# Expert strips of 1024, 1024, 1024 and 512 columns in place of four of 896, in a two-layer decoder trunk

## The chip, the cores and the metric

The kernel runs on one core of a Trainium2 chip. The metric is the device time of one launch in microseconds (us), the median of the runs. All of the model's weights come from HBM once per launch.

## The reference

A trunk of two layers over 256 positions of width 1024, all in float32. Layer 0 mixes with two groups of attention heads and has a dense gated layer (2816 wide). Layer 1 mixes with a gated linear recurrence and has eight experts of width 3584, of which each position takes its best two:

```python
logits = h @ router                       # 256 x 8
top_vals, top_idx = top_k(logits, 2)
gates = softmax(top_vals)
combine = sum(one_hot(top_idx, 8) * gates[..., None], axis=-2)
for e in range(8):
    y = y + combine[:, e:e+1] * ((silu(h @ w_gate[e]) * (h @ w_up[e])) @ w_down[e])
```

Gate and up are 1024 x 3584 each, down is 3584 x 1024. The change touches only this part.

## The kernel before, in words

The engines run side by side, each with its own list of work, and hold each other by semaphores. The stages come in the order of the reference: layer 0, layer 1's recurrence, the routing, and then the experts, which take about the last 1050 us.

**Products in three parts.** To keep float32's precision with the faster fp32r products, every weight is split into a high part (ScalarE, a copy that rounds, line 1269) and a low part (VectorE, the difference, line 1744). `three` (lines 478 to 480) then issues three products for each block: high by high, high by low, low by high.

**One expert.** For each expert 128 slots of tokens are gathered into `XE` (tile `xt`), transposed, with high and low parts. The expert's 3584 inner columns are cut into `STRIPS` = 4 strips of `FS` = 896. A strip has 12 steps, each of them one chunk of weights:

- steps 0 to 7, gate and up in turn: 256 rows of 896 columns, held as 128 x 1792. A chunk gives 12 products of 448 columns into `gate_up_bank` (tile `work`), one bank for each kind and half.
- steps 8 to 11, down of the strip before: 256 rows of 1024 columns (the last of them 128 rows, since a strip has 7 blocks of 128). Each block gives 6 products of 512 columns into `ybank` (tile `acc`).

In step 7 ScalarE applies silu to the gate banks (line 1317) and behind it VectorE multiplies by the up banks (line 1845), both into `hidden`. TensorE waits for that (`hidden_ready`) before step 0 of the next strip, which writes the same banks. After step 0 TensorE transposes `hidden` into two spare banks, seven blocks of 128 (`hidden_T`, line 861). ScalarE takes their high part (`hidden_high`, line 1309, in its step 1), VectorE their low part (`hidden_low`, line 1833, in its step 2), and the down steps of the strip use them as the stationary side.

Two things lie between the steps. In strip 1 the last expert's result is scattered back to the tokens (line 899, after steps 3 and 5). In strip 2 the next expert's tokens are gathered (`XN` by `sel`, line 825, after step 3, placed by ScalarE, line 1339, and VectorE, line 1868), and after step 6 `selT` and the slots' gates are made (lines 830, 834) in the banks that this placing frees.

**Order and buffers.** The steps of expert i, strip g, run 0 to 7 and then the down steps of strip g - 1; strip 0 carries the down steps of the last strip of expert i - 1. The first expert's strip 0 has no down steps; after the last expert's strip 3 its own down steps follow bare. Experts 1 to 6 are a hardware loop of three passes of two.

SyncE issues one transfer per chunk into a ring of six raw slots (`RAW`), as soon as VectorE has split the chunk six places earlier. ScalarE splits a chunk five places ahead of TensorE (`AHEAD`), into a ring of six pairs of high and low (`hi_lo`, `hi_lo_e`), as soon as TensorE has used up the chunk six places earlier. VectorE follows ScalarE. The low parts of the first five chunks of all are made by GpSimd (line 1005), while VectorE works out the routing (lines 1752 to 1806).

Of the kernel before, what the change touches and what calls it, by code (L numbers as in the profile page):

```python
# [11 lines left out]
ALU = mybir.AluOpType  # L12
# [102 lines left out]
def trunk(nc, x, positions, norm_mix, norm_ffn, w_in_ab, fgate_bias, w_out_ab, w_in_c, lower_bounds,  # L115
# [80 lines left out]
    with ExitStack() as ctx:  # L196
# [45 lines left out]
        hidden = sb("hidden", [P, FS])  # L242
# [101 lines left out]
        def chunk_of(g, s, first, last):  # L344

            if first and g == 0:
                return s
            if last and g == STRIPS:
                return STEPS * g - (STEPS - GU) + s - GU
            return STEPS * g - (STEPS - GU) + s  # L350

        def width_of(s):
            if s < GU:
                return 2 * FS
            return min(2 * D, (BLOCKS - 2 * (s - GU)) * D)

# [28 lines left out]
        USE_Y, USE_X, USE_SEL, USE_LAST_Y = 2, 5, 6, 9  # L385

# [42 lines left out]
        def _(pe):  # L429
# [416 lines left out]
            def item(i, par, first, last):  # L846
# [8 lines left out]
                def hidden_T(g):  # L855
                    u = transposed_use(g, first)
                    pe.wait_ge(sem("hidden_ready"), i * (2 * STRIPS) + 2 * g)
                    for b, blocks in enumerate((range(0, 4), range(4, BLOCKS))):
                        ps = claim_spare(b, u)
                        for f in blocks:  # L860
                            tr = nc.tensor.transpose(ps[:, P * (f % 4):P * (f % 4) + P], hidden[:, P * f:P * f + P], ident)  # L861
                        tr.then_inc(sem(f"spare_full{b}"), 1)

                def gate_up(g, s, c):
                    kc, kind = divmod(s, 2)
                    w = [v[:, 0:2 * FS].rearrange("p (k n) -> p k n", k=2) for v in ready(c)]
                    if s == 0:
                        wait_some(pe, sem("hidden_ready"), i * (2 * STRIPS) + 2 * g)
                    for half in range(2):
                        for k in range(2):  # L870
                            x_ = [XE[:, par, m, 2 * kc + k, :] for m in range(2)]
                            mm = three(gate_up_bank[kind][half][:, 0:HALF], x_, [v[:, k, HALF * half:HALF * half + HALF] for v in w],
                                       kc == k == 0, kc == 3 and k == 1)
                        if kc == 3 and half == 0:
                            mm.then_inc(sem("half_full"), 1)
                    mm.then_inc(sem("chunk_used"), 1)

                def down(g, s, c):
                    strip, d = (g - 1) % STRIPS, s - GU
                    blocks = range(2 * d, min(2 * d + 2, BLOCKS))  # L880
# [3 lines left out]
                    if d in (0, 2):  # L884
                        pe.wait_ge(*spare_free(d // 2, i, transposed_use(g, first)))
                    for f in blocks:
                        for col in range(2):
                            h_ = [HTE[:, m, P * f:P * f + P] for m in range(2)]
                            mm = three(ybank[col][:, :], h_, [v[:, f - 2 * d, 512 * col:512 * col + 512] for v in w],
                                       strip == 0 and f == 0, strip == STRIPS - 1 and f == BLOCKS - 1)  # L890
                            if strip == STRIPS - 1 and f == BLOCKS - 1 and col == 0:
                                mm.then_inc(sem("first_columns"), 1)
                    mm.then_inc(sem("chunk_used"), 1)
# [43 lines left out]
        def _(sp):  # L937
# [14 lines left out]
            def items(p):  # L952
                def item(i, e, first, last):
                    for g, s in steps_of(first, last):
                        c = chunk_of(g, s, first, last)
                        sp.wait_ge(sem("split_lo"), i * PER_EXPERT + (N0 + c - RAW + 1))
                        dst = raw[:, raw_slot(c), 0:width_of(s)]
                        if s < GU:
                            kc, kind = divmod(s, 2)
                            w = (w_gate_moe, w_up_moe)[kind][0][e]  # L960
                            src = w[256 * kc:256 * kc + 256, FS * g:FS * g + FS].rearrange("(k p) n -> p k n", p=P)
                            dst = dst.rearrange("p (k n) -> p k n", n=FS)
                        else:
                            r0 = FS * ((g - 1) % STRIPS) + 2 * P * (s - GU)
                            w = w_down_moe[0][e if g > 0 else e - 1]
                            src = w[r0:r0 + P * (width_of(s) // D), :].rearrange("(k p) n -> p k n", p=P)
                            dst = dst.rearrange("p (k n) -> p k n", n=D)
# [16 lines left out]
        def _(pool):  # L984
# [17 lines left out]
            for c in range(AHEAD):  # L1002
                pool.wait_ge(sem("split_hi"), N0 + c + 1)
                high_, low_ = ring_slot(c)
                nc.gpsimd.tensor_tensor(low_[:, 0:2 * FS], raw[:, raw_slot(c), 0:2 * FS], high_[:, 0:2 * FS].bitcast(F32),
                                        ALU.subtract).then_inc(sem("split_lo"), 1)
        @block.scalar
        def _(act):
# [256 lines left out]
            def high_e(i, c, width, *free):  # L1265

                act.wait_ge(*landed(i, c))
                act.wait_ge(*free)
                nc.scalar.activation(ring_slot(c)[0][:, 0:width], raw[:, raw_slot(c), 0:width], ACT.Copy).then_inc(sem("split_hi"), 1)  # L1269

            def pass_start(p, which):
                for c in which:
# [6 lines left out]
                    high_e(NE * p, c, 2 * FS, *free)  # L1279
# [19 lines left out]
            def item(i, par, first, last):  # L1299
# [6 lines left out]
                def hidden_high(g):  # L1306
                    for b, w in enumerate((4 * P, FS - 4 * P)):
                        ps = there(b, transposed_use(g, first))
                        nc.scalar.activation(HTE[:, 0, 512 * b:512 * b + w], ps[:, 0:w], ACT.Copy).then_inc(sem("hidden_high"), 1)

                def silu(g, c):
                    for half in range(2):
                        if half == 0:
                            act.wait_ge(sem("half_full"), i * (2 * STRIPS) + (2 * g + 1))
                        else:
                            act.wait_ge(*consumed(i, c - 1))
                        nc.scalar.activation(hidden[:, HALF * half:HALF * half + HALF], gate_up_bank[0][half][:, 0:HALF],
                                             ACT.Silu).then_inc(sem("hidden_silu"), 1)
# [10 lines left out]
                for g, s in steps_of(first, last):  # L1329
                    if s == 1 and not (first and g == 0) or (last and (g, s) == (STRIPS, GU)):  # L1330
                        hidden_high(g)
                    if s == 7:
                        silu(g, chunk_of(g, s, first, last))
                    if (g, s) == (1, 0) and not first:
                        scaled(1 - par, i, chunk_of(0, STEPS - 1, first, last))
# [8 lines left out]
                    if (g, s) in ahead:  # L1344
# [5 lines left out]
                        high_e(i, c, width_of(ahead[g, s][1]), *free)  # L1350
                if last:
                    scaled(par, i + 1, chunk_of(STRIPS, STEPS - 1, first, last))
# [16 lines left out]
        def _(dve):  # L1369
# [370 lines left out]
            def low_e(i, c, width):  # L1740
# [3 lines left out]
                nc.vector.tensor_tensor(low_[:, 0:width], raw[:, raw_slot(c), 0:width], high_[:, 0:width].bitcast(F32),  # L1744
# [82 lines left out]
            def item(i, par, first, last):  # L1827
                ahead = ahead_of(first, last)

                def hidden_low(g):  # L1830
                    for b, w in enumerate((4 * P, FS - 4 * P)):
                        dve.wait_ge(sem("hidden_high"), i * (2 * STRIPS) + (2 * (g - 1) + 1 + b))
                        nc.vector.tensor_tensor(HTE[:, 1, 512 * b:512 * b + w], spare[b][:, 0:w],
                                                HTE[:, 0, 512 * b:512 * b + w].bitcast(F32), ALU.subtract)\
                            .then_inc(sem(f"spare_free{b}"), 1)

                def gated_up(g, c):
                    for half in range(2):
                        dve.wait_ge(sem("hidden_silu"), i * (2 * STRIPS) + (2 * g + 1 + half))
                        if half == 0:  # L1840
                            dve.wait_ge(sem("half_full"), i * (2 * STRIPS) + (2 * g + 2))
                        else:
                            dve.wait_ge(*consumed(i, c))
                        at = slice(HALF * half, HALF * half + HALF)
                        nc.vector.tensor_tensor(hidden[:, at], hidden[:, at], gate_up_bank[1][half][:, 0:HALF],
                                                ALU.mult).then_inc(sem("hidden_ready"), 1)
# [7 lines left out]
                for g, s in steps_of(first, last):  # L1854
                    if s == 2 and not (first and g == 0) or (last and (g, s) == (STRIPS, GU)):
                        hidden_low(g)
                    if s == GU and g < STRIPS:
                        gated_up(g, chunk_of(g, GU - 1, first, last))
                    if first and (g, s) == (1, 0):
                        gated_up(0, chunk_of(0, GU - 1, first, last))  # L1860
# [14 lines left out]
                    if (g, s) in ahead:  # L1875
                        low_e(i, chunk_of(*ahead[g, s], first, last), width_of(ahead[g, s][1]))
# [6 lines left out]
            def items(p):  # L1883
                if p:
                    for c in range(AHEAD):
                        low_e(NE * p, c, 2 * FS)
# [36 lines left out]
```

## Time and profile before

| | |
|---|---|
| time, median of 3 runs | 1638.68 us (1636.95 to 1639.34) |
| time of the profiled execution | 1636.6 us |
| its span, first to last instruction | 1634.6 us |
| mean granted clock of TensorE | 0.974 |
| TensorE products busy | 1521.5 us, 93% |
| VectorE busy | 1170.2 us, 72% |
| ScalarE busy | 983.5 us, 60% |
| GpSimd busy | 29.2 us, 2% |
| DMA | 430.66 MB, mean 263 GB/s |

Products are pipelined: a matmul's own duration (some 0.36 to 0.39 us) overlaps the next, and the distance between two starts is what it costs. In the chain of work that ended last, a product's piece is that distance. "work" and "acc" are PSUM banks, "hi_lo" and "hi_lo_e" the two halves of the split ring.

### The profile page before, as it was taken

Reading aid. Unit: us, or ns where it says so; the run is one execution under the profiler, and the core shown is the slowest. Engines: PE = TensorE matmul, PEld = TensorE weight load, DVE = VectorE, ACT = ScalarE, POOL = GpSimd, SP = SyncE. Lnnn points to the kernel's source line nnn. Section 1 sums busy time; section 2 is a strip of 40 time slices with the busy share of each in tenths; the row PEclk is TensorE's granted clock in tenths of the full one; section 3 lists DMA queues with packets and bytes.
Section 4 is the critical chain, followed back from the end, with each engine's and each line's share of the span. In section 5 each row is a group of like instructions: output and inputs, shape, how many; then the busy total and the mean of one; then the engine's idle time right before and its main releaser. Section 6 shows DMA issues by size and latency. Waiting matters only on the chain.

```text
span 1634.6 us, 21091 instructions
## 1 busy us (share of the span) xinstructions
PE 1521.5 (93%) x8031; PEld 1320.8 (81%) x8031; DVE 1170.2 (72%) x1091; ACT 983.5 (60%) x889; POOL 29.2 (2%) x17
## 2 busy tenths in 40 slices
PE   4988899997999489999999989999989999999996
PEld 4776788876987389888888878898878889888884
DVE  5564555444665558888788868788878888888873
ACT  4454543444344357776776666677667677677663
POOL 1000000000000500000000000000000000000000
PEclk9999999998999699999999999999999999999998
DMA  8431365552443369999999889999998999999981
GB/s 298 127 125 64 107 217 191 181 195 88 148 134 113 113 205 358 327 381 331 328 371 339 318 324 335 322 370 352 314 362 317 315 349 373 342 324 373 339 323 48
DMA packets 149933, 430.66 MB, mean 263 GB/s; under 512 B 10633, under 2 KB 33466, under 8 KB 149818
## 3 DMA queue, kind: packets, MB, share of 16 engines
q1 hardware_dynamic: 146896, 426.80, 73.7%
q10 hardware_dynamic: 2930, 2.39, 0.5%
q8 instruction: 72, 1.18, 0.3%
q14 instruction: 35, 0.29, 0.1%
HBM read 428.11 MB, written 1.05 MB: 263 GB/s over the span
## 4 chain that ended last, share of the span: by engine, by line
PE 86%; DVE 6%; ACT 4%; issue 3%; ACTq 1%; DVEq 0%
PE work L478 17%; PE work L479 17%; PE work L480 17%; PE acc L478 8%; PE acc L479 8%; PE acc L480 8%; PE acc L825 2%; PE acc L899 2%; PE acc L861 2%; ACT hi_lo L1269 1%; DVE hi_lo L326 1%; ACT hi_lo L320 1%; PE acc L737 1%; PE work L579 1%; DVE xt L1868 1%
## 5 line engine op out<-in xcount | busy, mean ns | idle before, releaser
L1744 DVE TENSOR_TENSOR hi_lo<-raw,hi_lo 128x1792 fp32r<-128x1792 f32 (+1 forms) x189 | 362.9, 1937 | 152.1 <-ACT hi_lo L1269 151.6
L1269 ACT ACTIVATE hi_lo_e<-raw 128x1792 fp32r<-128x1792 f32 (+1 forms) x192 | 340.4, 1774 | 131.3 <-PE work L480 67.7
L1744 DVE TENSOR_TENSOR hi_lo_e<-raw,hi_lo_e 128x1792 fp32r<-128x1792 f32 (+2 forms) x190 | 394.7, 2106 | 26.3 <-ACT hi_lo_e L1269 25.5
L1269 ACT ACTIVATE hi_lo<-raw 128x1792 fp32r<-128x1792 f32 (+1 forms) x192 | 310.9, 1632 | 87.7 <-PE work L480 57.3
L478 PE MATMUL work<-hi_lo,xt 128*128 128x448 f32 (+1 forms) x788 | 304.2, 386 | 11.4 <-issue 4.5
L480 PE MATMUL work<-hi_lo,xt 128*128 128x448 f32 (+1 forms) x788 | 295.1, 374 | 0.0
L479 PE MATMUL work<-hi_lo,xt 128*128 128x448 f32 (+1 forms) x788 | 294.9, 374 | 0.0
L326 DVE TENSOR_TENSOR hi_lo<-raw,hi_lo 128x2048 fp32r<-128x2048 f32 x69 | 157.8, 2291 | 137.5 <-ACT hi_lo L320 137.4
L320 ACT ACTIVATE hi_lo<-raw 128x2048 fp32r<-128x2048 f32 x69 | 131.6, 1912 | 120.4 <-PE work L480 61.3
L478 PE MATMUL work<-hi_lo_e,xt 128*128 128x448 f32 x508 | 190.0, 374 | 0.0
L479 PE MATMUL work<-hi_lo_e,xt 128*128 128x448 f32 x508 | 186.4, 367 | 0.0
L480 PE MATMUL work<-hi_lo_e,xt 128*128 128x448 f32 x508 | 186.2, 366 | 0.0
L478 PEld LDWEIGHTS work<-hi_lo,xt 128*128 128x128 f32 x788 | 148.5, 188 | 34.9 <-issue 15.2
L479 PEld LDWEIGHTS work<-hi_lo,xt 128*128 128x128 f32 x788 | 148.6, 189 | 21.2 <-issue 3.3
L480 PEld LDWEIGHTS work<-hi_lo,xt 128*128 128x128 f32 x788 | 148.4, 188 | 18.8
L478 PE MATMUL acc<-hi_lo,hT 128*128 128x512 f32 x278 | 109.6, 394 | 5.8 <-DVE hT L1581 4.6
L479 PE MATMUL acc<-hi_lo,hT 128*128 128x512 f32 x278 | 109.2, 393 | 0.0
L480 PE MATMUL acc<-hi_lo,hT 128*128 128x512 f32 x278 | 109.1, 393 | 0.0
L480 PEld LDWEIGHTS work<-hi_lo_e,xt 128*128 128x128 f32 x508 | 96.0, 189 | 7.8
L478 PEld LDWEIGHTS work<-hi_lo_e,xt 128*128 128x128 f32 x508 | 96.3, 189 | 7.2
L479 PEld LDWEIGHTS work<-hi_lo_e,xt 128*128 128x128 f32 x508 | 96.3, 190 | 6.9
L479 PE MATMUL acc<-hi_lo_e,hT 128*128 128x512 f32 x258 | 100.5, 390 | 0.0
(263 smaller groups left out, 1916.8 us busy)
## 6 DMA issues: line engine op xcount, KB each, us to landing
raw<-in_w_gate_moe SPq DMA_DIRECT2D x128, 896.0 KB, 6.2
raw<-in_w_up_moe SPq DMA_DIRECT2D x128, 896.0 KB, 6.3
raw<-in_w_down_moe SPq DMA_DIRECT2D x96, 1024.0 KB, 7.0
raw<-in_w_in_c SPq DMA_DIRECT2D x32, 512.0 KB, 4.4
raw<-in_w_down_moe SPq DMA_DIRECT2D x32, 512.0 KB, 6.2
raw<-in_w_in_ab SPq DMA_DIRECT2D x24, 512.0 KB, 9.3
raw<-in_w_gate_ffn SPq DMA_DIRECT2D x22, 512.0 KB, 4.0
raw<-in_w_up_ffn SPq DMA_DIRECT2D x22, 512.0 KB, 5.1
```

What stands on the lines that cost most here:

```text
L320: nc.scalar.activation(parts_of(key)[0], raw[:, n % RAW, :], ACT.Copy).then_inc(sem("split_hi"), 1)
L326: tensor_tensor(parts_of(key)[1], raw[:, n % RAW, :], parts_of(key)[0].bitcast(F32), ALU.subtract).then_inc(sem("split_lo"), 1)
L478: nc.tensor.matmul(out, sh, mh, start=start, stop=False, skip_group_check=True)
L479: nc.tensor.matmul(out, sh, ml, start=False, stop=False, skip_group_check=True)
L480: return nc.tensor.matmul(out, sl, mh, start=False, stop=stop, skip_group_check=True)
L579: last = nc.tensor.matmul(ps[0:NE, 0:SEQ], narrow[:, m, k, :], v[:, k, :], start=(k == m == 0 and v is HTH), stop=(k == KD - 1 and m == 1 ...
L737: last = nc.tensor.matmul(ps[CHUNK * m:CHUNK * m + CHUNK, CHUNK * u:CHUNK * u + CHUNK], kk[:, h, s0:s0 + CHUNK], qq[:, h, s0:s0 + CHUNK], ...
L825: last = nc.tensor.matmul(ps[:, P * k:P * k + P], XN[:, t, kk:kk + P], sel[:, t, :], start=(t == 0), stop=(t == T - 1))
L861: tr = nc.tensor.transpose(ps[:, P * (f % 4):P * (f % 4) + P], hidden[:, P * f:P * f + P], ident)
L899: nc.tensor.matmul(ps[:, :], selT[:, p_, P * t:P * t + P], ye[:, 512 * col:512 * col + 512], start=True, stop=True).then_inc(sem(f"spare_f ...
L1269: nc.scalar.activation(ring_slot(c)[0][:, 0:width], raw[:, raw_slot(c), 0:width], ACT.Copy).then_inc(sem("split_hi"), 1)
L1744: nc.vector.tensor_tensor(low_[:, 0:width], raw[:, raw_slot(c), 0:width], high_[:, 0:width].bitcast(F32), ALU.subtract).then_inc(sem("spli ...
```

## The change

The four strips of an expert are 1024, 1024, 1024 and 512 columns wide. Every chunk of weights is now 128 x 2048:

- A strip of 1024 has 8 chunks of gate and up (256 rows of 1024 columns) with 12 products of 512 columns each, and 4 of down.
- The strip of 512 has 4 chunks of gate and up (512 rows of 512 columns, four blocks of 128 rows in a chunk), again 12 products of 512 columns, and 2 of down. Its silu and gating work on two halves of 256 columns of one bank.
- `GU` stays 8 as the number of the first down step, `PER_EXPERT` goes from 48 to 42 chunks.
- `hidden` is transposed 4 + 4 blocks at a time (2 + 2 for the strip of 512) instead of 4 + 3.
- Strip 0 now carries the 2 down chunks of the last expert's strip of 512, strips 1 to 3 carry 4 each.
- GpSimd's, ScalarE's and VectorE's splits all work on 2048 columns. The scatter and the gather stay after the same steps.

```diff
-FS = 896
-STRIPS = FFE // FS
-HALF = FS // 2
-BLOCKS = FS // P
+STRIP = (1024, 1024, 1024, 512)
+STRIPS = len(STRIP)
+STRIP_AT = tuple(sum(STRIP[:g]) for g in range(STRIPS))
+K_EACH = tuple(CHUNK_F // w for w in STRIP)
+GATE_UP = tuple(2 * KD // k for k in K_EACH)
+DOWN = tuple(w // (2 * P) for w in STRIP)
 RING = 2 * SPLIT
-GU = 8
-STEPS = 12
-PER_EXPERT = STRIPS * STEPS
+GU = max(GATE_UP)
+PER_EXPERT = sum(GATE_UP) + sum(DOWN)
...
-            steps = [(g, s) for g in range(STRIPS) for s in range(STEPS) if not (first and g == 0 and s >= GU)]
-            return steps + [(STRIPS, s) for s in range(GU, STEPS)] if last else steps
+            steps = []
+            for g in range(STRIPS):
+                steps += [(g, s) for s in range(GATE_UP[g])]
+                if not (first and g == 0):
+                    steps += [(g, GU + d) for d in range(DOWN[g - 1])]
+            return steps + [(STRIPS, GU + d) for d in range(DOWN[-1])] if last else steps
...
+        def half_of(g, kind, half):
+
+            w = STRIP[g] // 2
+            at = slice(w * half, w * half + w)
+            return at, gate_up_bank[kind][half][:, :] if w == 512 else gate_up_bank[kind][0][:, at]
...
-                    for b, blocks in enumerate((range(0, 4), range(4, BLOCKS))):
+                    n = DOWN[g - 1]
+                    for b in range(2):
                         ps = claim_spare(b, u)
-                        for f in blocks:
-                            tr = nc.tensor.transpose(ps[:, P * (f % 4):P * (f % 4) + P], hidden[:, P * f:P * f + P], ident)
+                        for f in range(n):
+                            at = P * (n * b + f)
+                            tr = nc.tensor.transpose(ps[:, P * f:P * f + P], hidden[:, at:at + P], ident)
...
-                    for half in range(2):
-                        for k in range(2):
-                            x_ = [XE[:, par, m, 2 * kc + k, :] for m in range(2)]
-                            mm = three(gate_up_bank[kind][half][:, 0:HALF], x_, [v[:, k, HALF * half:HALF * half + HALF] for v in w],
-                                       kc == k == 0, kc == 3 and k == 1)
+                    for half in range(halves):
+                        for k in range(ke):
+                            x_ = [XE[:, par, m, ke * kc + k, :] for m in range(2)]
+                            mm = three(gate_up_bank[kind][half][:, :], x_, [v[:, k, 512 * half:512 * half + 512] for v in w],
+                                       kc == k == 0, ke * kc + k == KD - 1)
...
-                nc.gpsimd.tensor_tensor(low_[:, 0:2 * FS], raw[:, raw_slot(c), 0:2 * FS], high_[:, 0:2 * FS].bitcast(F32),
+                nc.gpsimd.tensor_tensor(low_, raw[:, raw_slot(c), :], high_.bitcast(F32),
                                         ALU.subtract).then_inc(sem("split_lo"), 1)
```

## Rows read from the trace of the kernel before

**Rows 1.** The page, the chain that ended last, share by engine.
```profile
PE 86%; DVE 6%; ACT 4%; issue 3%; ACTq 1%; DVEq 0%
```

**Rows 2.** One expert, gather to gather: busy time by engine, clock, DMA share, GB/s.
```profile
core 0: us, PE busy (x) PEld busy (x) DVE busy (x) ACT busy (x) POOL busy (x), PEclk, DMA share, GB/s
...
771.40:898.95 127.55, 127.23 (x629) 112.20 (x628) 107.50 (x75) 91.15 (x69) 0.00 (x0) 1.00 0.96 346
```

**Rows 3.** The table of waits, 700 to 1600 us: total us, times, longest.
```profile
ACT hi_lo_e L1269 <- PE work L480: 58.8, 104, 1.7
...
PEld acc L830 <- DVE xt L1868: 3.2, 7, 0.5
...
PE acc L834 <- DVE xt L1868: 1.6, 7, 0.3
```

**Rows 4.** The chain that ended last in order of time: start us, us, what.
```profile
701.16 0.20 PE work L478
...
718.19 0.23 PE acc L478
...
727.72 0.20 PE work L478
```

**Rows 5.** TensorE's timeline in the dense layer: start us, us, instruction.
```profile
247.82 0.39 PE L478 MATMUL work<-hi_lo,xt 128*128 128x512 f32 x1
...
253.03 0.39 PE L480 MATMUL work<-hi_lo,xt 128*128 128x512 f32 x1
```

**Rows 6.** Instructions by form, 700 to 1600 us: busy us, mean ns.
```profile
L1744 DVE TENSOR_TENSOR hi_lo<-raw,hi_lo 128x1792 fp32r<-128x1792 f32 x111 | 223.0, 2024 | 101.8 <-ACT hi_lo L1269 101.8
...
L1269 ACT ACTIVATE hi_lo_e<-raw 128x1792 fp32r<-128x1792 f32 x109 | 186.0, 1706 | 79.0 <-PE acc L480 55.2 <-PE work L480 23.2
...
L1744 DVE TENSOR_TENSOR hi_lo_e<-raw,hi_lo_e 128x2048 fp32r<-128x2048 f32 x57 | 128.8, 2286 | 1.5 <-ACT hi_lo_e L1269 1.4
L1269 ACT ACTIVATE hi_lo_e<-raw 128x2048 fp32r<-128x2048 f32 x58 | 111.3, 1919 | 36.6 <-PE work L480 35.6 <-PE acc L480 0.8
...
L1845 DVE TENSOR_TENSOR hidden<-hidden,work 128x448 f32<-128x448 f32 x56 | 32.1, 615 | 0.0
...
L1317 ACT ACTIVATE hidden<-work 128x448 f32<-128x448 f32 x56 | 30.6, 546 | 34.9 <-PE work L480 34.6
```

**Rows 7.** The timeline of VectorE and GpSimd during the routing.
```profile
543.46 3.99 POOL L1005 TENSOR_TENSOR hi_lo<-raw,hi_lo 128x1792 fp32r<-128x1792 f32 x1 [150.17 <-ACT hi_lo L1269]
...
547.22 2.39 DVE L1752 TENSOR_TENSOR XN<-XN,gain_row 128x2048 f32<-128x2048 f32 x1
548.00 9.42 POOL L1005 TENSOR_TENSOR hi_lo<-raw,hi_lo 128x1792 fp32r<-128x1792 f32 x2 [0.55 <-ACT hi_lo L1269]
...
557.38 7.87 POOL L1005 TENSOR_TENSOR hi_lo_e<-raw,hi_lo_e 128x1792 fp32r<-128x1792 f32 x2
557.49 3.87 DVE L1765 TENSOR_TENSOR route<-route 128x2 f32<-128x2 f32 x1
...
561.63 3.65 DVE L1768 TENSOR_SCALAR route<-route 128x2 f32<-128x2 f32 x1 [0.27 <-ACT route L1285]
```

**Rows 8.** The timeline of ScalarE and VectorE, placing the next expert's tokens.
```profile
904.99 1.92 ACT L1269 ACTIVATE hi_lo<-raw 128x2048 fp32r<-128x2048 f32 x1 [1.83 <-PE work L480]
...
909.14 1.28 DVE L1868 TENSOR_TENSOR xt<-acc,xt 128x512 fp32r<-128x512 f32 x2
```

**Rows 9.** VectorE's timeline, the gating of a strip.
```profile
719.90 1.14 DVE L1845 TENSOR_TENSOR hidden<-hidden,work 128x448 f32<-128x448 f32 x2
```

**Rows 10.** The chain in order of time, after the last strip's products.
```profile
1604.73 0.61 ACT hT L1309
...
1605.36 0.70 DVE hT L1833
```

**Rows 11.** Transfers into the raw ring, issues from 775 to 900 us.
```profile
DMA to landing us min/median/max: 4.9/6.7/8.0
```

**Rows 12.** DMA rate in 40 slices of 0 to 60 us, chunks of 2 KB rows.
```profile
GB/s 0 142 368 398 392 362 369 355 356 298 211 351 353 354 396 382 386 391 386 384 388 388 386 300 18 0 0 31 265 378 25 23 227 376 85 113 340 246 0 82
```

More of the change, by code:

```diff
@@ L241, in trunk @@
         logits = sel[0:NE, :, :].rearrange("p t q -> p (t q)")
-        hidden = sb("hidden", [P, FS])
+        hidden = sb("hidden", [P, max(STRIP)])
         HTH, HTL = (xt[:, 2048 * m:2048 * m + 2048].rearrange("p (k q) -> p k q", k=KD) for m in range(2))
@@ L344, in chunk_of @@
         def chunk_of(g, s, first, last):
+            before = sum(GATE_UP[:g]) + sum(DOWN[h - 1] for h in range(g)) - DOWN[-1]
             if first and g == 0:
                 return s
[L348 to L355, printed above, removed]
+            if last and g == STRIPS or s < GU:
+                return before + s % GU
+            return before + GATE_UP[g] + s - GU
         def ring_slot(c):
@@ L879, in down @@
                     strip, d = (g - 1) % STRIPS, s - GU
-                    blocks = range(2 * d, min(2 * d + 2, BLOCKS))
+                    n = DOWN[strip]
+                    blocks = range(2 * d, 2 * d + 2)
                     w = [v.rearrange("p (f n) -> p f n", n=D) for v in ready(c)]
@@ L889, in down @@
                             mm = three(ybank[col][:, :], h_, [v[:, f - 2 * d, 512 * col:512 * col + 512] for v in w],
-                                       strip == 0 and f == 0, strip == STRIPS - 1 and f == BLOCKS - 1)
-                            if strip == STRIPS - 1 and f == BLOCKS - 1 and col == 0:
+                                       strip == 0 and f == 0, strip == STRIPS - 1 and f == 2 * n - 1)
+                            if strip == STRIPS - 1 and f == 2 * n - 1 and col == 0:
                                 mm.then_inc(sem("first_columns"), 1)
@@ L1263, in _, with high_e @@
             evacuate_T("hgrn_out", gain["hgrn_out"], range(KD // 4, KD // 2))
-            def high_e(i, c, width, *free):
+            def high_e(i, c, *free):
                 act.wait_ge(*landed(i, c))
                 act.wait_ge(*free)
-                nc.scalar.activation(ring_slot(c)[0][:, 0:width], raw[:, raw_slot(c), 0:width], ACT.Copy).then_inc(sem("split_hi"), 1)
+                nc.scalar.activation(ring_slot(c)[0], raw[:, raw_slot(c), :], ACT.Copy).then_inc(sem("split_hi"), 1)
             def pass_start(p, which):
@@ L1278, in pass_start @@
                         free = (sem("acc_full"), 8)
-                    high_e(NE * p, c, 2 * FS, *free)
+                    high_e(NE * p, c, *free)
             norm(3, (sem("acc_free"), 11), (sem("acc_free"), 12))
@@ L1306, in hidden_high @@
                 def hidden_high(g):
-                    for b, w in enumerate((4 * P, FS - 4 * P)):
+                    w = P * DOWN[g - 1]
+                    for b in range(2):
                         ps = there(b, transposed_use(g, first))
-                        nc.scalar.activation(HTE[:, 0, 512 * b:512 * b + w], ps[:, 0:w], ACT.Copy).then_inc(sem("hidden_high"), 1)
+                        nc.scalar.activation(HTE[:, 0, w * b:w * b + w], ps[:, 0:w], ACT.Copy).then_inc(sem("hidden_high"), 1)
                 def silu(g, c):
                     for half in range(2):
-                        if half == 0:
-                            act.wait_ge(sem("half_full"), i * (2 * STRIPS) + (2 * g + 1))
+                        if half == 0 and STRIP[g] > 512:
+                            act.wait_ge(sem("half_full"), i * (2 * (STRIPS - 1)) + (2 * g + 1))
                         else:
                             act.wait_ge(*consumed(i, c - 1))
-                        nc.scalar.activation(hidden[:, HALF * half:HALF * half + HALF], gate_up_bank[0][half][:, 0:HALF],
-                                             ACT.Silu).then_inc(sem("hidden_silu"), 1)
+                        at, ps = half_of(g, 0, half)
+                        nc.scalar.activation(hidden[:, at], ps, ACT.Silu).then_inc(sem("hidden_silu"), 1)
                 def scaled(p_, experts, c):
@@ L1331, in item @@
                         hidden_high(g)
-                    if s == 7:
+                    if g < STRIPS and s == GATE_UP[g] - 1:
                         silu(g, chunk_of(g, s, first, last))
                     if (g, s) == (1, 0) and not first:
-                        scaled(1 - par, i, chunk_of(0, STEPS - 1, first, last))
+                        scaled(1 - par, i, chunk_of(0, GU + DOWN[-1] - 1, first, last))
                     if (g, s) == (2, 5):
@@ L1349, in item @@
                             free = consumed(i, c - RING)
-                        high_e(i, c, width_of(ahead[g, s][1]), *free)
+                        high_e(i, c, *free)
                 if last:
-                    scaled(par, i + 1, chunk_of(STRIPS, STEPS - 1, first, last))
+                    scaled(par, i + 1, chunk_of(STRIPS, GU + DOWN[-1] - 1, first, last))
             def items(p):
@@ L1738, in _, with low_e @@
             residual([(sem("acc_full"), n + 5) for n in range(4)])
-            def low_e(i, c, width):
+            def low_e(i, c):
                 dve.wait_ge(sem("split_hi"), i * PER_EXPERT + (N0 + c + 1))
                 high_, low_ = ring_slot(c)
-                nc.vector.tensor_tensor(low_[:, 0:width], raw[:, raw_slot(c), 0:width], high_[:, 0:width].bitcast(F32),
+                nc.vector.tensor_tensor(low_, raw[:, raw_slot(c), :], high_.bitcast(F32),
                                         ALU.subtract).then_inc(sem("split_lo"), 1)
@@ L1830, in hidden_low @@
                 def hidden_low(g):
[L1831 removed]
+                    w = P * DOWN[g - 1]
+                    for b in range(2):
                         dve.wait_ge(sem("hidden_high"), i * (2 * STRIPS) + (2 * (g - 1) + 1 + b))
[L1833 to L1834 removed]
+                        nc.vector.tensor_tensor(HTE[:, 1, w * b:w * b + w], spare[b][:, 0:w],
+                                                HTE[:, 0, w * b:w * b + w].bitcast(F32), ALU.subtract)\
                             .then_inc(sem(f"spare_free{b}"), 1)
@@ L1857, in item @@
                     if s == GU and g < STRIPS:
-                        gated_up(g, chunk_of(g, GU - 1, first, last))
+                        gated_up(g, chunk_of(g, GATE_UP[g] - 1, first, last))
                     if first and (g, s) == (1, 0):
-                        gated_up(0, chunk_of(0, GU - 1, first, last))
+                        gated_up(0, chunk_of(0, GATE_UP[0] - 1, first, last))
                     if g == 1 and s in (4, 6) and not first:
@@ L1875, in item @@
                     if (g, s) in ahead:
-                        low_e(i, chunk_of(*ahead[g, s], first, last), width_of(ahead[g, s][1]))
+                        low_e(i, chunk_of(*ahead[g, s], first, last))
                 if last:
```

36 lines of the change are left out of this document (18 added, 18 removed).

## The prediction

> **What bounds the kernel now.** I began with the chain of work that ended last. TensorE holds 86% of it, VectorE and ScalarE 10% between them [rows 1]. Only the experts are edited, so I then took one steady expert by itself, from one gather of tokens to the next: 127.55 us, TensorE busy for 127.23 of them, VectorE for 107.50, ScalarE for 91.15, granted clock 1.00, DMA engines 96% busy at 346 GB/s [rows 2]. TensorE and DMA are both nearly full, so which one leads is the question. The table of waits answers it. ScalarE, first to touch a landed chunk, waits for TensorE to give back a slot of the ring (58.8 us in the largest group), and no wait for a transfer is listed [rows 3]. Data lie ready before their slot does. So TensorE's issue pace sets the stage, and a microsecond less of products is a microsecond less of kernel.
>
> **The products.** The pace is the distance between starts, as the products overlap. In the chain, 84 products of 448 columns start from 701.16 to 718.19, 0.2027 us each. The 42 of 512 columns behind them run from 718.19 to 727.72, 0.2269 us each [rows 4]. At 2.4 GHz (clock 1.00) the columns alone take 0.1867 and 0.2133, so a product costs 16 and 13.6 ns beside its columns. Does the longer form cost the same where gate and up run, with `xt` stationary and `work` as target? The dense layer has that very form: 24 of them start from 247.82 to 253.03, 5.21/23 = 0.2265 us each [rows 5]. I take 0.2269. An expert has 4 strips x 8 chunks x 12 = 384 products of 448 for gate and up now. After the change it has 28 chunks x 12 = 336 of 512, the same 172,032 columns. That is 384 x 0.2027 = 77.85 us against 336 x 0.2269 = 76.24 us: 1.61 us an expert, 12.9 us for eight. The low bound of the gain: if a 512-column gate product kept the 16 ns of the short one, it would take 0.2294, the gain would be 0.78 an expert, 6.2 in all. The high bound, with the dense layer's 0.2265: 13.9.
>
> The down products (28 blocks x 6 = 168 an expert, all of 512 columns), the 28 transposes, the gather and the scatter stay in number and size: nothing.
>
> The Trainium skill, "TensorE: Matmul & The Clock Gate", section "Back-to-back issue gap", puts an isolated warm product at its columns over 2.4 GHz plus 2.5 ns, 189 and 216 ns for our two widths. By it the two versions of an expert would differ by 0.1 us and the whole change by 1 us. The rows above are 14 and 11 ns over that rule.
>
> **The splits.** ScalarE's split of a chunk goes from 1.70 to 1.92 us, VectorE's from 2.02 to 2.29, the gating product takes 0.615 for 448 columns [rows 6]. Per expert there are 42 full chunks where there were 32 of 1792, 12 of 2048 and 4 of 1024 columns: the same 86,016 columns and six fixed costs fewer. A chunk takes TensorE 12 x 0.2269 = 2.72 us instead of 2.43, against VectorE's 2.29 instead of 2.02. The cover is as good as before. Nothing on the path.
>
> **Ahead of the experts.** GpSimd splits the first five chunks while VectorE works out the routing, and the rows show them getting into each other's way: VectorE's two-column operation at 557.49 lasts 3.87 us and the one at 561.63 lasts 3.65, both ending where a GpSimd split ends [rows 7]. These are on the chain. The five splits grow from about 3.93 us to 3.93 x 2048/1792 = 4.49. The first starts 0.2 later (ScalarE's longer split before it) and ends at 548.2. The `XN` product, 2.39 us from 547.22, then has to wait for it, and the second GpSimd split waits for that product: it begins near 550.5 instead of 549.6. Four splits of 4.49 end at 568.5 instead of 565.3. All of the routing behind, the gather and the first expert come 3.2 us later. Bounds: 0, if VectorE's small operations got between the splits, and 3.4.
>
> The first strip of the first expert has no down products to cover its gating. Its chain of two ScalarE splits, two silus, a VectorE split and two gatings grows by some 0.2 + 0.2 + 0.15 + 0.25 + 0.15 = 0.95 us [rows 6], TensorE's two chunks beside it by 0.58: a loss of 0.4 (bounds 0 and 1).
>
> **Inside an expert, where waits go.** Three places.
> (a) The gather of the next expert's tokens. `selT` and the gate are transposed after step 6 of strip 2 and need the banks that VectorE's `xt` operations free. ScalarE's split starts when step 4 is consumed, at 904.99, and VectorE frees the second bank at 909.14 + 1.28 = 910.42, 5.43 us later [rows 8]. TensorE needs 2 x 2.43 = 4.87 us for steps 5 and 6 now, and waits: 3.2 us of the weight load and 1.6 us of the product over seven experts [rows 3]. Both splits in this chain are already 2048 wide, so it does not grow, while TensorE's two steps grow to 5.45. The wait closes. I take 2.5 us of gain, between 1.6 and 4.8.
> (b) The next strip's first gate product overwrites the banks, so it waits for the gating. Now the gating ends at 719.90 + 1.14 = 721.04, 2.85 us after the last up product at 718.19 [rows 4, 9], and four down chunks (9.5 us) cover it. After the change strip 0 has only the two down chunks of the 512 strip behind it, 24 x 0.2269 = 5.45 us. The chain grows by at most 0.82 (two silus 0.16, two splits 0.48, two gatings 0.18 [rows 6]) and starts 0.29 earlier relative to the end: about 3.4 us after it. 2.0 us remain, nothing lost. What stands behind such a wait is everything on TensorE.
> (c) Strip 3 has four chunks of gate and up, of which three (8.2 us) cover the transposed `hidden` of strip 2. ScalarE evacuates it after the transposes and VectorE after its split of the following chunk: the first bank is free some 0.9 + 1.2 + 1.9 + 2.3 + 0.7 = 7.0 us after step 0, and down begins 0.9 + 8.2 = 9.1 us after it. Nothing lost.
>
> **The end.** The last strip's hidden is transposed bare: four transposes, 0.61 us on ScalarE, 0.70 on VectorE before the first down product [rows 10]. Halves of 256 columns instead of 512 make that two transposes, about 0.38 and 0.41: 0.8 less (bounds 0.4 and 1.0).
>
> **The transfers.** SyncE's issues carry 1 MB each, 42 instead of 48 an expert, the same 44.04 MB. They must come at 44.04/125.9 = 350 GB/s instead of 345. They land 4.9 to 8.0 us after issue [rows 11]. The deadline is long: a raw slot is free when VectorE has split its chunk, about 4.5 us after TensorE gave back the ring slot, and the new chunk is wanted six chunks (16.3 us) after that giving-back, so 11.8 us remain. Rows of 2 KB, which the 512 strip has, ran at 382 to 396 GB/s in the first stage [rows 12]. Hidden. The loop's two jumps back stay.
>
> **The sum.** -12.9 - 2.5 - 0.8 + 3.2 + 0.4 = -12.6. The profiled execution took 1636.6 us (span 1634.6 and 2.0 around it), so 1624.0 beside it. The median of the runs, 1638.7, lies 2.1 above it, so I forecast 1626.
>
> **The rivals.** First, the long product costs 16 ns too: gain 6.7 us less, 1632.5. Rows 5 speak against it, in the same form. Second, the width buys nothing (the page's rule, worked out here as a surplus that is almost equal and small for both widths): -1.0 - 3.3 + 3.6 leaves 1638, no change. Two measured paces stand against it. Third, on the other side, the thin cover of strip 0: VectorE is two splits behind when the gating's turn comes, so it ends 3.4 + 4.6 = 8.0 us after the last up product, 2.5 over the cover, seven times: +17.8, giving 1644. It decides from 1.8 us of stall, a gating 7.25 us after the end. For it speaks that VectorE is busy for 84% of an expert [rows 2]; against it that it idles before nearly every split now, and that its share falls. Fourth, DMA: 346 GB/s at 96% busy is little headroom. Below 345 GB/s the change loses; at 340 an expert takes 129.5 us and the kernel 1654. Against it stand the 7 of 11.8 us that a transfer uses, and the faster rates of rows 12.
>
> **How the numbers follow.** A change of 0.2%, 3.3 us, is about what a measurement of this kernel can tell from none. Chances: the forecast (1621 to 1631) 0.76, the first rival 0.07, the second 0.02, the third 0.05, the fourth 0.05, something unseen 0.05. Faster: 0.76 + 0.07 and some of the unseen and of the milder ends of the third, 0.88. Same 0.05, slower 0.07. The bounds of the terms together (gain of products 6.2 to 13.9, gather 1.6 to 4.8, end 0.4 to 1.0, losses 0 to 4.4) reach from 1619 to 1635. The range is 1619 to 1633.
>
> **What would show it.** Gate and up products 0.227 us apart; an expert of about 125.5 us between gathers; GpSimd's splits at 4.5 us and the first expert product 3 us later; the `xt` waits gone; gating some 3.4 us after the last up product and no gap before step 0 of strip 1; ScalarE still waiting for TensorE. Wrong would be: a gap before step 0 of strip 1 or before the down steps of strip 3, ScalarE waiting for transfers, or gate products at 0.229 and more.

## The result: 1617.2 us against 1639.0, more than was forecast

The changed kernel takes 1617.2 us (median, 1613.9 to 1618.7), the kernel before, measured beside it, 1639.0. The ratio is 0.9866, 95% interval 0.9849 to 0.9884, a gain of 21.8 us. I had forecast faster, 1626 us, with a range of 1619 to 1633. The direction held, the size did not: the time lies below the range.

The profiled execution of the changed kernel took 1613.9 us, its span is 1612.1. Its chain by engine, as against [rows 1]:

```profile
PE 88%; DVE 5%; ACT 4%; issue 2%; ACTq 1%; DVEq 0%
```

"issue", time in which nothing shown is waited for, fell from 3% to 2%. One steady expert, gather to gather (the columns are those of [rows 2]), and one line of the table of waits (650 to 1560 us), which answers to the first of [rows 3]:

```profile
779.58:905.04 125.46, 125.46 (x580) 103.22 (x580) 107.03 (x69) 90.27 (x63) 0.00 (x0) 1.00 0.97 351
```

```profile
ACT hi_lo_e L1280 <- PE work L487: 54.5, 95, 1.0
```

An expert takes 125.46 us instead of 127.55, TensorE is busy for all of it, and ScalarE still waits for TensorE. DMA moves 351 GB/s instead of 346 and is in nobody's way. The chain in order of time, steps 1 to 7 of a strip 0 and the down chunks behind them:

```profile
831.64 0.23 PE work L485
...
850.73 0.23 PE acc L485
...
856.17 0.23 PE work L485
```

84 gate and up products of 512 columns take 850.73 - 831.64 = 19.09 us, 0.2273 each with the slower first one after the transposes. That is the pace that the down products had [rows 4].

So an expert of the steady kind behaved. These two differ by 2.09 us and the means of all steady experts by 2.01 (127.49 and 125.48), eight times 16 at most, and the losses forecast ahead of the experts were there too. The rest had to come from elsewhere. Where shows when the gathers are laid side by side. These are gathers in the chain (start us, us), the two around the loop's first jump back, first of the kernel before, then of the changed one:

```profile
898.95 3.57 PE acc L825 x32
1033.64 3.57 PE acc L825 x32
```

```profile
905.04 3.57 PE acc L832 x32
...
1033.24 3.57 PE acc L832 x32
```

An expert that holds a jump back took 1033.64 - 898.95 = 134.69 us before and takes 128.20 now. At the second jump it is 134.12 and 127.96. Over a steady expert the two jumps cost 7.2 + 6.6 = 13.8 us before and 2.7 + 2.5 = 5.2 now. That is 8.6 us which my sum did not have. The chain at the first jump, before:

```profile
952.97 2.23 issue
955.20 0.46 PE work L478
...
957.89 2.77 issue
960.66 1.75 PE acc L861 x7
962.42 0.37 PE work L478
```

and after:

```profile
955.50 0.90 issue
956.40 0.49 PE work L485
...
959.18 0.23 PE work L487
959.41 0.44 PE acc L870 x4
959.85 0.23 PE work L485
```

Before there are two stalls, one ahead of step 0 and one between step 0 and the transposes of `hidden`. The second leaves TensorE at the lower clock for a while: products 0.37 us apart, seven transposes in 1.75 us that take 0.77 elsewhere, and a mean granted clock of 0.53 from 960.66 to 963.86. After, only the first stall is left (953.53 to 956.40 between starts). There the chain runs through a split of VectorE that ends at 955.48, which is why only 0.90 us count as "issue"; that split is for a chunk several steps later, and TensorE cannot have waited for it.

### The profile page after: what moved, and what is told of

The parts are those of the page before. It is cut to its first block, busy times and chain, and to the rows that moved or that the text cites. A ratio compares the mean times of both kernels' runs of the same rounds, so it can differ in the third digit from the quotient of the medians.

```text
span 1612.1 us, 19990 instructions
## 1 busy us (share of the span) xinstructions
PE 1505.3 (93%) x7647; PEld 1247.7 (77%) x7647; DVE 1168.1 (72%) x1043; ACT 975.6 (61%) x841; POOL 32.4 (2%) x17
## 4 chain that ended last, share of the span: by engine, by line
PE 88%; DVE 5%; ACT 4%; issue 2%; ACTq 1%; DVEq 0%
PE work L485 18%; PE work L487 18%; PE work L486 18%; PE acc L485 8%; PE acc L486 8%; PE acc L487 8%; PE acc L832 2%; PE acc L910 2%; PE acc L870 2%; DVE hi_lo L327 1%; ACT hi_lo L321 1%; PE acc L744 1%; PE work L586 1%; DVE xt L1416 1%; ACT hi_lo L1280 0%
## 5 line engine op out<-in xcount | busy, mean ns | idle before, releaser
L1756 DVE TENSOR_TENSOR hi_lo<-raw,hi_lo 128x2048 fp32r<-128x2048 f32 x165 | 378.0, 2291 | 125.7 <-ACT hi_lo L1280 124.7
L1756 DVE TENSOR_TENSOR hi_lo_e<-raw,hi_lo_e 128x2048 fp32r<-128x2048 f32 x166 | 376.2, 2287 | 32.8 <-ACT hi_lo_e L1280 32.0
L1280 ACT ACTIVATE hi_lo<-raw 128x2048 fp32r<-128x2048 f32 x168 | 322.1, 1919 | 117.0 <-PE work L487 69.1
L1280 ACT ACTIVATE hi_lo_e<-raw 128x2048 fp32r<-128x2048 f32 x168 | 322.4, 1920 | 91.1 <-PE work L487 60.0
L485 PE MATMUL work<-hi_lo,xt 128*128 128x512 f32 x664 | 268.2, 404 | 7.0 <-DVE hidden L1858 4.4
L487 PE MATMUL work<-hi_lo,xt 128*128 128x512 f32 x664 | 259.6, 391 | 0.0
L486 PE MATMUL work<-hi_lo,xt 128*128 128x512 f32 x664 | 259.3, 391 | 0.0
L327 DVE TENSOR_TENSOR hi_lo<-raw,hi_lo 128x2048 fp32r<-128x2048 f32 x69 | 157.8, 2291 | 138.7 <-ACT hi_lo L321 138.6
L321 ACT ACTIVATE hi_lo<-raw 128x2048 fp32r<-128x2048 f32 x69 | 131.6, 1912 | 120.9 <-PE work L487 63.0
L485 PE MATMUL work<-hi_lo_e,xt 128*128 128x512 f32 x504 | 199.9, 397 | 4.6 <-DVE hi_lo L1756 4.6
L487 PE MATMUL work<-hi_lo_e,xt 128*128 128x512 f32 x504 | 196.6, 390 | 0.0
L486 PE MATMUL work<-hi_lo_e,xt 128*128 128x512 f32 x504 | 196.4, 390 | 0.0
L485 PEld LDWEIGHTS work<-hi_lo,xt 128*128 128x128 f32 x664 | 125.0, 188 | 36.3 <-issue 10.2
L485 PE MATMUL acc<-hi_lo,hT 128*128 128x512 f32 x368 | 144.0, 391 | 4.6 <-DVE hT L1593 4.6
L486 PEld LDWEIGHTS work<-hi_lo,xt 128*128 128x128 f32 x664 | 125.1, 188 | 28.1 <-issue 3.3
L487 PEld LDWEIGHTS work<-hi_lo,xt 128*128 128x128 f32 x664 | 125.1, 188 | 26.7
L486 PE MATMUL acc<-hi_lo,hT 128*128 128x512 f32 x368 | 143.8, 391 | 0.0
L487 PE MATMUL acc<-hi_lo,hT 128*128 128x512 f32 x368 | 143.6, 390 | 0.0
L485 PEld LDWEIGHTS work<-hi_lo_e,xt 128*128 128x128 f32 x504 | 94.7, 188 | 23.9 <-issue 5.5
L487 PEld LDWEIGHTS work<-hi_lo_e,xt 128*128 128x128 f32 x504 | 94.6, 188 | 20.1
L486 PEld LDWEIGHTS work<-hi_lo_e,xt 128*128 128x128 f32 x504 | 94.8, 188 | 18.5
L485 PEld LDWEIGHTS acc<-hi_lo,hT 128*128 128x128 f32 x368 | 69.5, 189 | 19.3 <-DVE hi_lo L327 4.9
```

The source lines that it names most:

```text
L321: nc.scalar.activation(parts_of(key)[0], raw[:, n % RAW, :], ACT.Copy).then_inc(sem("split_hi"), 1)
L327: tensor_tensor(parts_of(key)[1], raw[:, n % RAW, :], parts_of(key)[0].bitcast(F32), ALU.subtract).then_inc(sem("split_lo"), 1)
L485: nc.tensor.matmul(out, sh, mh, start=start, stop=False, skip_group_check=True)
L486: nc.tensor.matmul(out, sh, ml, start=False, stop=False, skip_group_check=True)
L487: return nc.tensor.matmul(out, sl, mh, start=False, stop=stop, skip_group_check=True)
L1280: nc.scalar.activation(ring_slot(c)[0], raw[:, raw_slot(c), :], ACT.Copy).then_inc(sem("split_hi"), 1)
```

## The experiments

**What took the second stall away?** Theory A: it is a wait for TensorE's instructions. By this theory they are fetched in blocks, after a jump back only what the first block still holds past the loop's head is at hand, and the next block comes later. The changed kernel has 27 products and transposes fewer ahead of the head, two instructions each (a weight load and a product), so the head lies elsewhere in its block. Theory B: after a jump another engine is late with something that the transposes need, and the new strips cover it.

The tool is a block of instructions that do nothing, put where TensorE waits for its inputs anyway:

```diff
+            for _ in range(64):
+                pe.sem_inc(sem("pad"), 1)
             pe.wait_ge(sem("consts_in"), 16)
```

> The kernel before, with 64 increments of an otherwise unused semaphore at the head of TensorE's program, where TensorE waits for its inputs anyway. They do no work and only push everything behind them 64 instructions further along in memory. Theory A (the second stall after each jump back of the expert loop comes from where the loop's head lies in the fetched blocks of instructions; the head is moved past a block's edge here): the stalls ahead of the transposes of hidden, 3.1 and 2.7 us with their slow clock behind them, vanish; the two experts behind a jump take some 130.2 us instead of 134.7 and 134.1, and the kernel about 1630.5. Theory B (the stall is another engine's lateness after the jump, which the new strips cover): nothing moves, 1639.

Measured 1631.4 us, ratio to the kernel before 0.9959 (0.9944 to 0.9973), 6.7 us. The second stall is gone: step 0 runs straight into the transposes, and the experts behind a jump take 132.1 and 132.0 us. The two experts gained less than was expected, 132 us instead of 130.2, since the lower clock still followed the one stall here (granted clock 0.54 from 958.3 to 961.7 us): products and transposes together cost 1.6 us more at either jump. 64 instructions of no work make the kernel before faster. Theory B cannot give that.

```diff
+            for _ in range(54):
+                pe.sem_inc(sem("pad"), 1)
```

> The changed kernel with 54 such increments ahead of TensorE's program, which puts the loop's head back to about where it lies in the kernel before (the first expert has 27 products and transposes fewer, two instructions each). Theory A: the second stall comes back at both jumps, experts behind a jump at about 132.5 us instead of 128.1, the kernel at about 1626, which is what was forecast for the change. Theory B: nothing moves, 1617.

Measured 1621.4 us, ratio 0.9911 (0.9894 to 0.9927), against 0.9866 without them. The same trick, aimed the other way, takes a good 7 of the 21.8 us back by the two ratios, 4 by the two medians, and 6.8 by the two experts. The stall stands again ahead of the transposes, 1.1 us of "issue" at the first jump and 2.5 at the second, and the two experts take 130.7 and 132.3 us. The place came out as expected, the size did not: 132.5 us for each and 1626 for the kernel had been expected.

```diff
+            for _ in range(16):
+                pe.sem_inc(sem("pad"), 1)
```

> The kernel before with 16 unused semaphore increments at the head of TensorE's program instead of 64: the loop's head moves towards a block's edge and not past it. Theory A (the stall falls where the fetched block of instructions ends): a product is two instructions, so the second stall after a jump moves 8 products earlier, from between the 12 products of step 0 and the transposes into step 0, after its 4th product; it lasts at least as long, and the time is that of the kernel before or up to 3 us more. Theory B (another engine is late at that point of the order of work): the stall stays ahead of the transposes.

The sharpest of the three. The chain of this kernel at the first jump:

```profile
954.36 2.32 issue
956.68 0.46 PE work L478
957.14 0.20 PE work L479
957.34 0.20 PE work L480
957.54 0.20 PE work L478
957.74 4.44 issue
962.18 0.74 PE work L479
962.92 0.37 PE work L480
```

Four products of step 0, then the stall, inside a chunk whose data and banks TensorE already uses. No semaphore stands there. It moved by exactly 16 instructions, and it grew to 4.4 us (5.4 at the second jump). The time was 1642.9 us, ratio 1.0031 (1.0015 to 1.0046), some 5 us more, where up to 3 had been expected.

The DMA records of the same traces bear it out. They keep the transfers that carry instructions apart: one queue moves blocks of 16,384 bytes, 72 of them in the kernel before. While a loop body runs straight on, one starts roughly every 25 us. Behind the first jump of the kernel before three come close together, at 952.42, 958.24 and 962.03 us. The first is through at 953.48, and the first stall ends at 955.20. The second is through at 959.22, and the second stall ends at 960.66. In the traces of both kernels and of the three with idle instructions there are sixteen gaps of over 1 us between two starts of TensorE from 640 to 1560 us, all behind a jump, and each ends 1.4 to 1.8 us after such a block is through. In the changed kernel a second block comes too (959.13 to 960.16), but TensorE still has instructions at hand and does not stop. With 16 idle instructions the second block came no earlier behind step 0's first product (2.98 us, against 3.04 without them), and eight products fewer were at hand to bridge it, so the stall grew by 1.7 us; at the second jump the block also came later, 4.2 us behind that product instead of 2.4. Theory A stands, and by the same timing the first stall is a wait for instructions as well.

**The change without that luck.** Both kernels with the loop written out on TensorE, SyncE, ScalarE and VectorE:

```diff
-                with pe.Fori(0, NE // 2 - 1) as m:
+                for m in range(NE // 2 - 1):
```

> The kernel before with the expert loop written out on all engines, six experts in line, so that no engine jumps back. Theory A and B alike: both stalls of each jump go, all experts at 127.5 us, 13.8 us less than before, about 1625. If instructions cannot be fetched fast enough in a straight line, stalls would appear elsewhere and it would gain less.

> The changed kernel with the expert loop written out on all engines. By the periods of its experts 5.2 us less than the changed kernel, about 1612. Against the kernel before with its loop written out this gives the change without any luck of the fetch: by the forecast's sum 12.6 us, by experts of 125.5 against 127.5 us and the other terms some 13.

Measured 1623.7 us (ratio 0.9920, 0.9904 to 0.9937) and 1609.8 us (0.9834, 0.9817 to 0.9850). All experts are now alike, 127.47 us in the one and 125.46 in the other, and from 640 to 1560 us no gap of over 1 us is left between two starts of TensorE. Between the two kernels stand 0.0086 x 1637 = 14.1 us, give or take 4 by the two intervals. That is the change by its own merit, near the forecast's 12.6; seven experts of 2.01 us make up 14.1, and what the first expert and the end gain is about what is lost ahead of the experts. The kernel before gained 13.1 from being written out, as its 13.8 us of jumps foretold, the changed one 5 by the ratios and 7 by the medians (5.2 by its experts).

**The loss ahead of the experts.** The timeline of GpSimd and VectorE in the changed kernel, which answers to [rows 7]:

```profile
542.75 15.58 POOL L1016 TENSOR_TENSOR hi_lo<-raw,hi_lo 128x2048 fp32r<-128x2048 f32 x3 [152.44 <-ACT hi_lo L1280]
...
558.29 8.93 POOL L1016 TENSOR_TENSOR hi_lo_e<-raw,hi_lo_e 128x2048 fp32r<-128x2048 f32 x2
```

```profile
553.97 4.39 DVE L1776 CAST route<-route 128x16 f32<-128x16 uint32 x1
558.39 4.41 DVE L1777 TENSOR_TENSOR route<-route 128x2 f32<-128x2 f32 x1
...
563.07 4.18 DVE L1780 TENSOR_SCALAR route<-route 128x2 f32<-128x2 f32 x1 [0.27 <-ACT route L1296]
```

Operations of two columns last nearly as long as a split of 4.5 us. Two runs asked how they wait. The first cuts every split in four:

```diff
-                nc.gpsimd.tensor_tensor(low_, raw[:, raw_slot(c), :], high_.bitcast(F32),
-                                        ALU.subtract).then_inc(sem("split_lo"), 1)
+                for q in range(4):
+                    at = slice(512 * q, 512 * q + 512)
+                    last = nc.gpsimd.tensor_tensor(low_[:, at], raw[:, raw_slot(c), at], high_[:, at].bitcast(F32),
+                                                   ALU.subtract)
+                last.then_inc(sem("split_lo"), 1)
```

> The changed kernel with each of GpSimd's five splits cut into four operations of 512 columns, the semaphore on the last. If VectorE's routing operations wait for the end of the GpSimd operation that runs, as forecast for the loss ahead of the experts, each now waits for a quarter: the three long waits of 4.2 to 4.4 us shrink to about 1.1 each or less, the first expert's gather starts some 8 us earlier, and the kernel is at about 1609. Rival (GpSimd holds VectorE back by its whole backlog of work, whatever the cut): no change, 1617.

Measured 1613.6 us, ratio 0.9866 (0.9842 to 0.9889): no gain over the changed kernel. From its VectorE timeline:

```profile
555.33 1.17 DVE L1780 TENSOR_TENSOR route<-route 128x2 f32<-128x2 f32 x1
...
558.98 1.19 DVE L1788 TENSOR_SCALAR route<-consts,route 128x8 f32<-128x8 f32 x1
...
568.76 1.18 DVE L1797 TENSOR_SCALAR route<-consts,route 128x8 f32<-128x8 f32 x1
```

A wait did shrink to 1.2 us, as the first theory said, but then nearly every operation behind it waits as well, one piece each, until GpSimd is done at 569.9 us. The first gather starts 31.8 us after VectorE's scaling of the norm instead of 33.2, 1.4 us sooner and not 8. My expectation counted only the three long waits, and the time came out as the rival had it. The two engines take turns, operation by operation, and the routing ends when the backlog does. This agrees with a rule of the Trainium skill, "SBUF — State Buffer", section "SBUF: two separate sides": VectorE's operations in a two-port mode, or with two inputs in SBUF beside a GpSimd operation that reads SBUF, share a port pair with GpSimd, and whoever starts first holds it for its whole instruction. So the remedy is to keep GpSimd away from the routing:

```diff
             for c in range(AHEAD):
                 pool.wait_ge(sem("split_hi"), N0 + c + 1)
+                if c == 3:
+                    pool.wait_ge(sem("sel_ready"), 1)
```

> The changed kernel with GpSimd's last two splits held back until VectorE has selected the first expert's tokens. If VectorE's routing operations wait for whichever GpSimd operation runs, and cutting the operations only multiplied the waits, then with no GpSimd operation left beside the routing only the wait for the third split remains (to about 558.3 us), the routing's other operations run at 0.2 us, the first gather starts some 8 us earlier and the kernel is at about 1609. The two splits, 4.4 us each, end before TensorE wants them. Rival (TensorE cannot begin before the held splits land, or something else before the first gather takes over): less than 3 us.

Measured 1609.2 us, ratio 0.9835 (0.9816 to 0.9855). The operation behind the first long wait takes 0.16 us instead of 4.41, and the first gather starts at 567.23 us instead of 572.82, although this execution was 2.7 us later at GpSimd's first split: 8.3 us of the routing, as expected. The whole kernel shows 5 us of them. By the medians it is 8. The slow clock after the first strip took 0.7 more here, and the intervals of some 3 us each cover the rest.

**The first strip.** Before strip 1 of the first expert TensorE stands for 4.6 us beyond its pace. The gating waits in VectorE's order behind a split nobody needs yet:

```diff
-                    if first and (g, s) == (1, 0):
+                    if first and (g, s) == (0, GATE_UP[0] - 1):
                         gated_up(0, chunk_of(0, GATE_UP[0] - 1, first, last))
```

> The changed kernel with VectorE's gating of the very first strip moved ahead of its split of step 7 (it stood behind it, and behind ScalarE's split of that step). The bare stall before strip 1 of the first expert, 4.8 us between two starts, should shrink to some 1.5 us, and with it perhaps the slow clock behind it: 1614 to 1612 against 1617. If the silus, and not the split ahead of the gating, set the end of it, less than 1 us.

Measured 1612.4 us, ratio 0.9845 (0.9829 to 0.9862), some 3.4 us less than the changed kernel, which the two intervals do not hold apart from nothing. The trace shows it plainly: the stall fell to 1.1 us, and the slow clock that followed it (1.7 us) did not come.

**Together.**

> The changed kernel with all three: loop written out, GpSimd's splits in quarters, the first gating moved ahead. If the three are independent, 1617 less 7.5 (as measured for the loop), 8 and 3 to 4: about 1598.

Measured 1603.4 us, ratio 0.9789 (0.9772 to 0.9805), 5 us more than expected. The quarters gave next to nothing, as by themselves. With the held-back splits in their place:

> The changed kernel with its loop written out, GpSimd's last two splits held back and the first gating moved ahead. Measured for the loop 5 to 7 us, for the gating 3.4, expected for the splits 8: about 1600, and faster than the version with the splits cut in quarters (ratio 0.979) by some 4 to 7 us.

Measured 1596.7 us (1594.5 to 1598.3), ratio 0.9751 (0.9734 to 0.9768): 41 us less than the kernel before and faster than the changed kernel by 1.2%. That is 6 us under the version with the quarters, as expected.

## Why the prediction was wrong, step by step

**TensorE's pace bounds the experts.** Right. ScalarE waits for TensorE in both traces.

**The products, -12.9.** Right. Measured 0.2273 us where 0.2269 was taken. An expert is shorter by 2.01 us, of which the products are some 1.6. The first rival, a long product of 0.2294 us, and the second, in which the width buys nothing, both fall.

**The gather, -2.5.** Right. VectorE's `xt` operations end 5.4 us after step 4 as before, TensorE's two steps now take as long, and the wait is gone. First VectorE's timeline in the changed kernel, then its chain:

```profile
915.54 1.28 DVE L1880 TENSOR_TENSOR xt<-acc,xt 128x512 fp32r<-128x512 f32 x2
```

```profile
916.79 0.22 PE acc L837 x2
917.01 0.55 PE acc L841 x4
```

The second bank is free at 916.82 us, `selT` starts at 916.79, and the gate product follows with no idle time between. What the products leave of an expert's gain, 2.01 - 1.61 = 0.40 us, is put down to it, 2.8 in all.

**Ahead of the experts, +3.2.** Right. From VectorE's scaling of the norm to the first gather it was 30.3 us before (540.6 to 570.8), now 33.2 (539.7 to 572.8): +2.9.

**The first strip, +0.4.** Right: the stall went from 4.25 to 4.60 us over the pace.

**The end, -0.8.** Right: from the first bare transpose to the first down product 1.94 us before, 1.25 now, -0.7.

**The thin cover of strip 0.** Its gating was forecast to end 3.4 us after the last up product. VectorE's timeline in the changed kernel:

```profile
852.69 1.28 DVE L1858 TENSOR_TENSOR hidden<-hidden,work 128x512 f32<-128x512 f32 x2
```

It ends at 853.97 us, 3.24 after 850.73, with 2.2 us of the two down chunks to spare. No stall stands before step 0 of strip 1 or before the down steps of strip 3.

**"The loop's two jumps back stay."** This is the step that failed. I gave the jumps no working and no term, though their stalls and the clock behind them cost 13.8 us. They stood in the chain, and in the same table of waits that [rows 3] come from:

```profile
PE acc L861 <- issue: 5.1, 2, 2.8
PE work L478 <- issue: 4.5, 2, 2.2
```

The jumps' cost did not stay: the change moved the loop's head in TensorE's instructions, and the stall before the transposes went at both jumps, -8.6 us. With the products as forecast and the other terms as measured, -12.9 - 2.8 - 0.7 + 2.9 + 0.3 - 8.6 = -21.8, against 21.8 measured. So close a match is partly luck: the interval of the ratio is 3 us wide on either side, and the two profiled executions, from which the terms are read, lie 22.7 us apart. The step also had no bounds. One taken from the trace, each second stall stays or goes, would have put the low end of the range at 1610.

The first stall after a jump, 2.5 to 2.9 us between two starts, is there in all versions with a loop and goes when the loop is written out; nothing else was tried on it. Why the lower clock follows a stall of that length in some kernels (0.37 us between products with 64 instructions added) and not in others (the changed kernel) remains open.

## What to carry to other kernels

Where a chain shows "issue" stalls behind a jump, any edit that changes the number of instructions ahead of it can make them come or go. The instruction transfers in the DMA records tell whether a stall is of this kind. Price such stalls from both sides, and compare two versions with the loop written out before crediting the edit. Small operations on VectorE that last as long as a GpSimd operation are waits, and cutting GpSimd's work finer only spreads them; move it to where VectorE's chain is not on the path. A product's price beside its columns was no larger for the wider form here (16 ns at 448 columns, 14 at 512), so wider products pay by their number.

## What the hardware showed that I had not expected

The place of a loop's head counts for some 12 us in 1640: 16 instructions that do nothing cost the kernel before 5 us, 64 gain it 6.7. Written out, it gains 13.1. With 4 products left in hand past the head the second stall was 4.4 and 5.4 us, with 12 it was 2.8 and 2.4, and in the changed kernel, whose head lies some 27 products earlier, it was nil. Each stall ended 1.4 to 1.8 us after a block of 16,384 bytes of instructions was through, the ones ahead of step 0 included.
